# AV multiplied by rounded parts and rests in three passes; the sample's row of Q summed on VectorE

### Which function is being tuned?

```python
def layer_prompt(x, mem, l, p):
    ...
    h = rmsnorm(x, g_norm[l])
    a_u, a_v, a_z, b_q, b_k, b_v, b_gd, b_z, c_q, c_z, gl = split_proj(h, w_in[l])
    a_u, a_v = jax.nn.gelu(a_u), jax.nn.gelu(a_v)
    vn = layernorm(a_v, ln_v_g[l], ln_v_b[l]).reshape(Bn, T // CHUNK_A, CHUNK_A, A_HEADS, A_HEAD_DIM)
    s = spatial_mix(vn, w_s[l], b_s[l], CHUNK_A).reshape(Bn, T, A_WIDTH)
    out_a = a_u * s * jax.nn.silu(a_z)
    q, k, v, g = gla_prep(b_q, b_k, b_v, b_gd, w_g_up[l], b_g[l])
    o, S = gla_chunked(q, k, v, g)
    out_b = gla_out(o, gn_g[l], b_z, x.dtype)
    mk, mv = mem_kv(mem, g_mem[l], w_mem_kv[l])
    out_c = cross_attn(c_q, mk, mv) * jax.nn.silu(c_z)
    x = x + merge(gl, b_gate[l], (out_a, out_b, out_c), w_branch[l], w_out[l])
    return x, S, mk, mv
```

### What was edited?

AV's weights and its 128 token columns are each split into a rounded part and a rest. ScalarE makes the rounded parts (1024 wide per unit, two units ahead, in two slots of `w_hi`), GpSimd the rests, and TensorE makes three passes of full 128x128 by 128x512 products in place of the strips. An AV chunk's slot is free for the next load once its rests are made. MV's rests move from VectorE to GpSimd. Two loads of GpSimd's queue come behind these in its order. For Q, VectorE sums the sample's row while it waits behind K's last unit, one set of matmuls joins it, and the strips of the sample's row go.

```diff
+def late_parts(name, n):
+
+    return PT_PARTS + 3 * (n // 2) + (n % 2 + 1 if name == "AV" else 3)
...
+SUMS_BEHIND = {("K", 3): (("Q", 0), ("Q", 1), ("Q", 2), ("Q", 3)), ("Q", 2): (("BZ", 0), ("BZ", 1), ("BZ", 2)), ("BZ", 1): (("BZ", 3),), ("BZ", 2): (("BZ", 4), ("BZ", 5)),
...
+                    elif UNITS[last][0] == "AV":
+                        sp.wait_ge(lo_done, late_parts(*UNITS[last]))
...
+            def chunk_low(n):
+
+                u = AT["AV", n]
+                pool.wait_ge(hi_done, late_parts("AV", n))
+                w = raw[:, u // 2 % RAW_SLOTS, :].rearrange("p (h k c) -> p h k c", h=2, c=HALF)[:, :, n % 2, :]
+                hi, low = (p[:, 1 + n % 2, :].rearrange("p (h c) -> p h c", h=2) for p in (w_hi, w_lo))
+                G.tensor_tensor(low, w, f32(hi), ALU.subtract).then_inc(lo_done, 1)
...
+            def slice_low(c):
+
+                u = AT["MV", 2 * c]
+                pool.wait_ge(hi_done, late_parts("MV", 2 * c))
+                src = raw[:, u // 2 % RAW_SLOTS, 0:UNIT].rearrange("p (k c) -> p k c", k=2)[:, :, 0:P]
+                hi, low = (p[:, 0, c * 2 * P:(c + 1) * 2 * P].rearrange("p (k c) -> p k c", k=2) for p in (w_hi, w_lo))
+                G.tensor_tensor(low, src, f32(hi), ALU.subtract).then_inc(lo_done, 1)
...
+            pool.wait_ge(sem("x_hi"), KT + 1)
+            for part, low in enumerate((xc_lo_a, xc_lo_b)):
+                four = slice(part * KT // 2, (part + 1) * KT // 2)
+                G.tensor_tensor(low[:, :, :], xo[:, four, :], f32(xc_hi[:, four, :]), ALU.subtract).then_inc(sem("x_lo"), 1)
+            pool.wait_ge(lo_done, PT_PARTS)
+            for n in range(2):
+                chunk_low(n)
             pool.wait_ge(sem("rows_done"), TURNS + KT // 2)
             pool.dma_start(lng, lng_in.broadcast_to([P, D])).then_inc(sem("ln_loaded"), 16)
             pool.dma_start(lnb, lnb_in.broadcast_to([P, D])).then_inc(sem("ln_loaded"), 16)
+
+            for c in range(KT // 2):
+                slice_low(c)
+                if c < KT // 2 - 1:
+                    chunk_low(2 * c + 2)
+                    chunk_low(2 * c + 3)
...
+            def own_high():
+
+                act.wait_ge(sem("p_turned"), 1)
+                A(xc_hi[:, :, :], xo[:, :, :], ACT.Copy).then_inc(sem("x_hi"), 1)
+
+            def chunk_high(n):
+
+                u = AT["AV", n]
+                act.wait_ge(w_loaded[u // 2 % RAW_SLOTS], 16 * (u // 2 // RAW_SLOTS + 1))
+                if n < 2:
+                    act.wait_ge(unit_done, AT["MK", KT - 1] + 1)
+                else:
+                    act.wait_ge(unit_done, AT["AV", n - 2] + 1)
+                w = raw[:, u // 2 % RAW_SLOTS, :].rearrange("p (h k c) -> p h k c", h=2, c=HALF)[:, :, n % 2, :]
+                A(w_hi[:, 1 + n % 2, :].rearrange("p (h c) -> p h c", h=2), w, ACT.Copy).then_inc(hi_done, 1)
...
+                for pair in WEIGHED.get((name, n), ()):
+                    weighed_out(pair)
+                if name == "PB" and n == 5:
+                    chunk_high(0)
+                    chunk_high(1)
                 if name == "AV" and n % 2:
                     slice_high(n // 2)
+                    if n < KT - 1:
+                        chunk_high(n + 1)
+                        chunk_high(n + 2)
...
-                    prompt_rows(0, slice(0, MEM), [xo[:, k, OWN:2 * OWN]] * 2, [w[:, kk, half * MEM:(half + 1) * MEM] for half in range(2)],
-                                k == 0, k == KT - 1)
-                    ins = sample_rows(1, slice(0, P), [xs[:, k, :]] * STRIPS, [w[:, kk, q * P:(q + 1) * P] for q in range(STRIPS)],
+                    ins = prompt_rows(0, slice(0, MEM), [xo[:, k, OWN:2 * OWN]] * 2, [w[:, kk, half * MEM:(half + 1) * MEM] for half in range(2)],
...
             def chunk_rows(n):
 
-                u = AT["AV", n]
-                w = raw[:, u // 2 % RAW_SLOTS, :].rearrange("p (h k c) -> p h k c", h=2, c=HALF)[:, :, n % 2, :]
+                hi, low = (p[:, 1 + n % 2, :] for p in (w_hi, w_lo))
+                xc_lo = (xc_lo_a, xc_lo_b)[n // (KT // 2)][:, n % (KT // 2), :]
                 start, stop = n == 0, n == KT - 1
                 if start:
                     pe.wait_ge(sem("rows_read"), TURNS + KT // 2)
+                    pe.wait_ge(sem("x_lo"), KT + 2)
+                pe.wait_ge(lo_done, late_parts("AV", n))
                 ins = None
-                for half in range(2):
-                    ins = sample_rows(4 + half, slice(0, HALF), [xo[:, n, q * REP:(q + 1) * REP] for q in range(STRIPS)],
-                                      [w[:, half, :]] * STRIPS, start, stop)
+                for part, (x, w) in enumerate(((xc_lo, hi), (xc_hi[:, n, :], hi), (xc_hi[:, n, :], low))):
+                    for half in range(2):
+                        ins = MM(ps[:, 4 + half, :], x, w[:, half * HALF:(half + 1) * HALF], start=start and part == 0, stop=stop and part == 2,
+                                 skip_group_check=True)
                 return ins
...
+            def query_row_add(n):
+
+                u = AT["Q", n]
+                w = raw[:, u // 2 % RAW_SLOTS, n % 2 * UNIT:(n % 2 + 1) * UNIT].rearrange("p (k c) -> p k c", c=HALF)
+                sums = row_sum["Q"]
+                dve.wait_ge(w_loaded[u // 2 % RAW_SLOTS], 16 * (u // 2 // RAW_SLOTS + 1))
+                if n == 0:
+                    dve.wait_ge(sem("xo_ready"), 8)
+                    link(V.tensor_scalar(sums, w[:, 0, :], xs[:, 0, 0:1], None, ALU.mult))
+                else:
+                    dve.wait_ge(row_summed, n)
+                    link(V.scalar_tensor_tensor(out=sums, in0=w[:, 0, :], scalar=xs[:, 2 * n, 0:1], in1=sums, op0=ALU.mult, op1=ALU.add))
+                V.scalar_tensor_tensor(out=sums, in0=w[:, 1, :], scalar=xs[:, 2 * n + 1, 0:1], in1=sums, op0=ALU.mult,
+                                       op1=ALU.add).then_inc(row_summed, 1)
...
-            def slice_low(c):
-
-                u = AT["MV", 2 * c]
-                dve.wait_ge(hi_done, SPLITS[NUNITS] + MT + c + 1)
-                src = raw[:, u // 2 % RAW_SLOTS, 0:UNIT].rearrange("p (k c) -> p k c", k=2)[:, :, 0:P]
-                hi, low = (p[:, 0, c * 2 * P:(c + 1) * 2 * P].rearrange("p (k c) -> p k c", k=2) for p in (w_hi, w_lo))
-                V.tensor_tensor(low, src, f32(hi), ALU.subtract).then_inc(lo_done, 1)
```

More of the change, by code:

```diff
@@ L84 @@
 RAW_SLOTS, UNIT_SLOTS, AHEAD = 7, 3, 4
-ROW_SUMMED = ("BZ", "CZ", "V", "GB", "AZ", "AU", "PB", "AV", "GC", "GA", "PC")
-SUMS_BEHIND = {("Q", 2): (("BZ", 0), ("BZ", 1), ("BZ", 2)), ("BZ", 1): (("BZ", 3),), ("BZ", 2): (("BZ", 4), ("BZ", 5)),
+PT_PARTS = SPLITS[NUNITS] + MT
+def late_parts(name, n):
+    return PT_PARTS + 3 * (n // 2) + (n % 2 + 1 if name == "AV" else 3)
+ROW_SUMMED = ("Q", "BZ", "CZ", "V", "GB", "AZ", "AU", "PB", "AV", "GC", "GA", "PC")
+SUMS_BEHIND = {("K", 3): (("Q", 0), ("Q", 1), ("Q", 2), ("Q", 3)), ("Q", 2): (("BZ", 0), ("BZ", 1), ("BZ", 2)), ("BZ", 1): (("BZ", 3),), ("BZ", 2): (("BZ", 4), ("BZ", 5)),
                ("CZ", 2): (("V", 0),), ("CZ", 3): (("V", 1),), ("CZ", 4): (("V", 2),), ("CZ", 5): (("V", 3),), ("CZ", 6): (("V", 4),),
@@ L94 @@
 SUMMED = {name: tuple(range(KT)) for name in ROW_SUMMED}
-SUMMED["BZ"], SUMMED["GA"] = tuple(range(6)), tuple(range(5))
+SUMMED["Q"], SUMMED["BZ"], SUMMED["GA"] = tuple(range(KT // 2)), tuple(range(6)), tuple(range(5))
 PLACED = [unit for units in SUMS_BEHIND.values() for unit in units]
@@ L101 @@
     ROW_UNITS += [AT[unit] for unit in SUMS_BEHIND.get(_unit, ())]
-JOINED = {("CQ", 1): "BZ", ("V", 1): "CZ", ("GB", 0): "V", ("AZ", 7): "GB", ("MK", 6): "AZ", ("PB", 7): "AU", ("AV", 0): "PB", ("GC", 7): "AV", ("GA", 0): "GC", ("PC", 0): "GA", ("PA", 4): "PC"}
+JOINED = {("Q", 3): "Q", ("CQ", 1): "BZ", ("V", 1): "CZ", ("GB", 0): "V", ("AZ", 7): "GB", ("MK", 6): "AZ", ("PB", 7): "AU", ("AV", 0): "PB", ("GC", 7): "AV", ("GA", 0): "GC", ("PC", 0): "GA", ("PA", 4): "PC"}
 GATES = {"GA": 0, "GB": 1, "GC": 2}
@@ L176, in bass_rows_step @@
         M_B = 4 * D + AH * OWN
-        ((mkv,), (_, rows_hi, _, bias, gate_left, _), (xg_hi, xg_lo)) = overlay(
+        ((mkv,), (_, rows_hi, _, bias, gate_left, xc_hi, xc_lo_a, _), (xg_hi, xg_lo)) = overlay(
             [("mkv", [P, 2 * KT * XW], F32)],
             [("ahead_rows_hi", [P, 2 * D], F32), ("rows_hi", [P, MT, D], F32R), ("ahead_bias", [P, M_B - 4 * D], F32), ("bias", [P, QW], F32R), ("gate_left", [P, 2, 3, P], F32R),
-             ("behind_bias", [P, 2 * KT * XW - M_B - D], F32)],
+             ("xc_hi", [P, KT, P], F32R), ("xc_lo_a", [P, KT // 2, P], F32R), ("behind_xc", [P, 2 * KT * XW - M_B - D - 3 * KT // 2 * P], F32)],
             [("xg_hi", [P, KT, XW], F32R), ("xg_lo", [P, KT, XW], F32R)])
@@ L225, in bass_rows_step @@
         gf, xres_sb, yrow = (ra[:, A_VC + i * WIDE:A_VC + (i + 1) * WIDE] for i in range(3))
+        scz = sb("scz", [P, WIDE])
         late_sum, later_sum = ra[:, A_AT + 2 * QW:A_AT + 2 * QW + D], ra[:, A_KC + WIDE:A_KC + WIDE + D]
```

(30 more changed lines are left out.)

### Where does the old version spend its time?

One profiled execution on the slowest core, in us unless ns is written; L12 is line 12 of the kernel. 1 busy time (PEld: TensorE's weight loads), 2 busy tenths in 40 slices (PEclk: granted clock), 3 DMA queues, 4 the chain that ended last, 5 costly groups with the idle time before them and its releaser, 6 DMA issues.

```text
span 289.2 us, 6357 instructions; the slowest of 8 cores (285.6 to 289.2 us)
## 1 busy us (share of the span) xinstructions
PE 278.2 (96%) x2726; PEld 168.1 (58%) x2726; DVE 196.8 (68%) x275; ACT 107.7 (37%) x182; POOL 42.5 (15%) x78
## 2 busy tenths in 40 slices
PE   8699999999999979899999999999999999999993
PEld 8699987333568845576594843643333343445551
DVE  0476803989985687999977259977955259894313
ACT  2568032889422286520618442150000144310022
POOL 0378006404020050101000000045000000000000
PEclk9998899988899998998999998998888899888897
DMA  6999999999999999999996574999999999999701
GB/s 146 275 349 324 307 273 319 228 345 340 338 312 307 343 328 331 343 359 317 341 315 242 219 261 152 308 331 313 310 361 339 337 346 314 311 302 341 290 2 37
DMA packets 21060, 84.28 MB, mean 291 GB/s; under 512 B 2636, under 2 KB 2680, under 8 KB 18984
## 3 DMA queue, kind: packets, MB, share of 16 engines
q1 hardware_dynamic: 17768, 73.57, 78.1%
q0 software_dynamic: 3184, 10.18, 11.0%
q10 hardware_dynamic: 80, 0.13, 0.1%
HBM read 82.75 MB, written 1.12 MB: 290 GB/s over the span
## 4 chain that ended last, share of the span: by engine, by line
PE 78%; DMA 17%; DVE 2%; issue 1%; ACT 1%; SPq 0%; DVEq 0%; ACTq 0%
PE ps L803 35%; PE ps L791 21%; PE ps L811 13%; DMA raw<-in_w_V 10%; DMA raw<-in_w_MK 4%; DMA ra<-in_xt 3%; PE ps L1215 1%; PE ps L1083 1%; PE ps L1060 1%; PE ps L1167 1%; PE ps L1310 1%; PE ps L850 0%; DVE mkv L1394 0%; DVE early L1394 0%; DVE ra L1394 0%
## 5 line engine op out<-in xcount | busy, mean ns | idle before, releaser
L803 PE MATMUL ps<-raw,xo 128*32 128x512 f32 (+1 forms) x576 | 74.9, 619 | 0.7 <-ACT mkv L667 0.7
L1394 DVE SCALAR_TENSOR_TENSOR ra<-raw,xs,ra 128x1024 f32<-128x1024 f32 x32 | 41.1, 1283 | 7.1 <-DMA raw<-in_w_GC 4.7
L803 PE MATMUL ps<-raw,turned 128*32 128x256 f32 (+1 forms) x384 | 35.9, 504 | 0.0
L803 PEld LDWEIGHTS ps<-raw,xo 128*32 128x32 f32 x576 | 17.0, 114 | 23.1 <-issue 18.4
L791 PE MATMUL ps<-mem_lo,w_hi 128*128 128x256 f32 x72 | 22.6, 313 | 0.2 <-DVE w_lo L1543 0.2
L1394 DVE SCALAR_TENSOR_TENSOR early<-raw,xs,early 128x1024 f32<-128x1024 f32 x14 | 18.0, 1284 | 6.4 <-DMA raw<-in_w_V 5.6
L803 PEld LDWEIGHTS ps<-raw,turned 128*32 128x32 f32 x384 | 13.2, 119 | 15.3 <-issue 8.5
L1359 DVE TENSOR_TENSOR w_lo<-raw,w_hi 128x1024 fp32r<-128x1024 f32 x12 | 14.6, 1220 | 10.6 <-ACT w_hi L470 10.6
L791 PE MATMUL ps<-mem_hi,w_lo 128*128 128x256 f32 x72 | 20.9, 290 | 0.0
L791 PE MATMUL ps<-mem_hi,w_hi 128*128 128x256 f32 x72 | 20.9, 290 | 0.0
L803 PE MATMUL ps<-raw,mkv 128*32 128x256 f32 (+1 forms) x320 | 19.6, 391 | 0.6 <-ACT mkv L537 0.6
(11 more groups left out here) (329 smaller groups left out, 483.1 us busy)
## 6 DMA issues: line engine op xcount, KB each, us to landing
raw<-in_w_BZ SPq DMA_DIRECT2D x4, 1024.0 KB, 36.0
raw<-in_w_CQ SPq DMA_DIRECT2D x4, 1024.0 KB, 17.3
raw<-in_w_CZ SPq DMA_DIRECT2D x4, 1024.0 KB, 17.1
raw<-in_w_V SPq DMA_DIRECT2D x4, 1024.0 KB, 25.1
raw<-in_w_GB SPq DMA_DIRECT2D x4, 1024.0 KB, 13.6
raw<-in_w_AZ SPq DMA_DIRECT2D x4, 1024.0 KB, 12.2
raw<-in_w_MK SPq DMA_DIRECT2D x4, 1024.0 KB, 11.3
raw<-in_w_AU SPq DMA_DIRECT2D x4, 1024.0 KB, 8.6
```

The costliest lines, as they stand in the source:

```text
L803: ins = MM(ps[r0:r0 + REP, b, cols], left[half][:, part * REP:(part + 1) * REP], right[half], start=start, stop=stop, skip_group_check=True)
L1394: V.scalar_tensor_tensor(out=sums, in0=w, scalar=x, in1=sums, op0=ALU.mult, op1=ALU.add).then_inc(row_summed, 1)
```

### How fast was the old version?

| | before |
|---|---|
| median of 3 runs (lowest to highest) | 290.12 us (289.93 to 291.94) |
| profiled execution | 291.03 us, span 289.2 us on the slowest core |
| PE, VectorE, ScalarE, GpSimd busy | 278.2, 196.8, 107.7, 42.5 us |
| mean DMA rate over the span | 291 GB/s |
| window 38 to 51 us (Q): PE busy, DMA share, GB/s | 13.00 us, 1.02, 302 |
| window 74 to 116 us (CQ to V): PE busy, DMA share, GB/s | 40.50 us, 1.00, 326 |
| window 160 to 193 us (AU and PB): PE busy, DMA share, GB/s | 33.00 us, 0.75, 245 |
| AV's four pairs of units start | 193.82, 205.10, 215.02, 224.94 us |
| last load of PA issued; PA's four loads, issue to landing | 252.79 us; 7.3 to 12.2 us |
| last load of OUT issued; the pass that reads it starts | 268.20 us; 276.09 us |

### Did it help?

Change in run time: +1.2%.

The changed kernel took 294.78 us (median of 4 runs, 294.3 to 295.05) against 290.77 us for the kernel before (median of 4 runs): a ratio of 1.0117, 95% interval 1.0078 to 1.0155. Taken again on another chip it was 295.01 against 291.28 us, 1.0102 (1.0063 to 1.0141). The forecast of 285.6 us was on the wrong side. The times are medians of all executions, the ratios and intervals compare only those in the faster of the chip's two states, so a ratio can differ a little from the quotient of two times.

A forecast was written before the change was run, and what follows sets the result against it. The prediction took TensorE to bound the kernel where AV runs: AV's three passes save 5.1 us, minus 0.6 for late data and startup, with nothing for Q, gives 4.5 us and 285.6 us, in a range of 283.2 to 288.6 us.

The forecast's parts named there:

- The cost of the three passes: In AV, six rounded products of 512 columns at an estimated 0.244 us each take 1.46 us a unit, against 2.10.
- nearer 4: AV's whole saving in us if the clock stays at 0.82 instead of that of the memory keys.
- the 5.1 us: AV's whole saving on TensorE: 0.64 us less a unit, over eight units.
- TensorE bounds the kernel there: In AV, MV and GC TensorE is busy 41.76 of 42 us; AV's 16.8 us are all on the path.
- margins of about 5 us: PA's and OUT's loads have about that margin before TensorE reads them, so most of the gain passes.
- late data and startup: Loads that can't all come sooner and a startup wait of some tenths take 0.6 us off the gain.
- The rests keep up: GpSimd's rests in AV: up to 3.8 us a unit, two with MV's slice 8.6 us, just fitting a round of 8.7.
- Q gives nothing: Q's strips leave perhaps 1 us of path, counted as nothing because loads set the pace up to the memory keys.
- The other side: GpSimd's subtractions, slowed by VectorE's sums, take 5 us a unit: 294 us; chance 0.06 for slower by over 1%.

### Why was the prediction wrong?

**The cause.** The change makes TensorE faster where the kernel has no use for it, and VectorE slower where it has. Without GpSimd's wide subtractions, but with the three passes, it took 292.46 us, level with the kernel before at 291.28 us (1.0013, 0.9978 to 1.0047); the whole change took 295.01 us on that chip (1.0102). So waiting for loads took back the whole gain, and the subtractions added 2.55 us (0.9%). That they did so mostly by holding VectorE up is read from the chain that ended last and from runs on another chip; how the 2.55 us divide between VectorE's late sums and TensorE's waits for the rests (0 to 3.7 us on the eight cores, 0 to 2.0 with the subtractions cut short) was not measured.

**The cost of the three passes: right for a clock of 1.00, but the saving was taken across two clocks.** I put six rounded products of 512 columns at 1.46 us a unit, from products half as wide; two units took 2.94 us, 1.47 each, where two took 4.20 us in strips. But the products that I measured by, and the changed stage, ran at a granted clock of 1.00, the strips at 0.81. At 1.00 two units in strips took 3.43 us (on another chip, in the kernel before with half of one block's bytes), and at 0.81 two units in three passes took 3.37 us (on a chip that granted 0.81). So at one clock four pairs save 2.0 us (at 1.00) or 3.3 us (at 0.81, where I had said nearer 4); the rest of the 5.1 us is the clock, and whether the change raised it the runs don't tell.

**TensorE bounds the kernel there: half right, and the step that took the gain away.** It was busy 41.76 of 42 us, but the loads were busy as well (a share of 0.99), and their end came hardly earlier. I held that PA and OUT had margins of about 5 us before TensorE reads them, and took 0.6 us off the gain for late data and startup together. For OUT that was wrong even on the core that I read: its loads were moving until close to 274 us, and the pass that reads the last of them starts at 276.09, some 2 us later:

```profile
271.00:274.00 3.00, 3.00 (x53) 1.46 (x44) 0.85 (x2) 0.00 (x0) 0.00 (x0) 0.87 0.81 339
274.00:277.00 3.00, 3.00 (x58) 1.81 (x58) 0.00 (x0) 1.87 (x3) 0.00 (x0) 1.00 0.00 0
```

On six of the eight cores TensorE already waited for loads in the last blocks before the change, 0.6 to 2.9 us, most on core 4:

```profile
L803 PE MATMUL ps<-raw,turned 128*32 128x256 f32 (+1 forms) x384 | 34.2, 484 | 2.9 <-DMA raw<-in_w_PA 2.9
```

With the three passes and subtractions cut to 32 columns it waited 7.4 to 10.1 us for the last four blocks of weights, on all eight. Halving one block's bytes made the kernel before faster by 1.1% (0.9816 to 0.997), and the one with the three passes and short subtractions no faster than that (0.9913, 0.9874 to 0.9953). And on a chip that granted a clock of about 0.985 the kernel before took 295.11 us, no less than the 291.28 us on one that granted about 0.93, though these chips may differ in more than the clock.

**The rests keep up: right in itself, as far as was tried.** GpSimd took 2.96 us a unit beside VectorE and TensorE waited 2.7 us for it in all, on the core profiled. With VectorE's sums cut to 32 columns and the rests whole, the kernel was 0.6% faster than the one before (0.9895 to 0.9979, on the chip on which that one took 301.95 us), as with the rests cut (0.9891 to 0.9987): at the clock of 0.81 granted there the rests' own length is harmless.

**The term that was missing: VectorE held up by GpSimd.** I asked whether VectorE would slow GpSimd, and not the reverse. A sum of two operands took 1.28 us alone and 3.22 us beside a subtraction; two of each took 6.6 us together. So VectorE was busy 40.24 of 42 us in place of 25.18, its sums freed the weights' slots late, and the DMA rate in that window fell from 334 to 282 GB/s on the slowest cores (from a mean of 325 to 297 over the eight cores). Eight such subtractions put into the kernel before, for nobody to read, cost 2.3% (1.0162 to 1.0299) on a chip on which that kernel took 301.95 us; most of that was one wait of 5.1 us of TensorE for a late result of VectorE and a lower granted clock behind it (0.62 and 0.69, from 0.81). The change with its rests made by VectorE itself was 0.7% faster than the kernel before there (0.9891 to 0.9975). The Trainium skill has this in its page "SBUF — State Buffer", section "Who interferes with whom": a VectorE instruction with two inputs in SBUF contends with a GpSimd instruction that reads SBUF, and the one that comes second waits for the whole of the other. The trace agrees: 3.22 us is the 1.28 us of the sum and 1.94 us of waiting.

**Q gives nothing: right.** Its part alone took 291.83 against 291.28 us (0.9973 to 1.0051).

**The other side.** I gave it 294 us, by GpSimd slowed to 5 us a unit. The time came, the mechanism did not, so that it came is chance: GpSimd took 3 us, and the harm ran through VectorE and its slots.

### What carries over to other kernels?

Before TensorE's time is counted as gain, look on all cores, not only the slowest one, for waits on loads in the stages that follow: with the DMA share near 0.99 from the changed stage almost to the last load, time saved turned into waiting here. Compare the cost of old and new at one granted clock: 4.20 against 2.94 us was 3.43 against 2.94 at the same one. Work moved to GpSimd is not free for VectorE when both read two operands from SBUF: add its length to VectorE's own in the stage, as if VectorE did it, and look at what VectorE's results release. An idle copy of the work put into the old kernel tests that alone, though not its size: a single wait and a change of clock can dominate it.

### What did the runs show of the hardware?

- GpSimd and VectorE took turns: in 6.6 us two 128x1024 subtractions and two 128x1024 sums. The wait stands in the records as a longer sum (3.22 us), not as idle time.
- The granted clock in the changed stage was 1.00 on the core profiled; before, with TensorE busy 41.76 of 42 us and AV in strips, it was 0.82. With short rests it was 1.00 too, so the other blocks in that stage ran faster as well, and that gain was lost to the loads with the rest. On the second chip it was 0.81 with the three passes too, so they don't set it by themselves.
- Two AV units in strips took 3.43 us at a granted clock of 1.00 and 4.20 us at 0.81; in three passes 2.94 and 3.37 us.
- In the kernel before with idle subtractions TensorE stood 5.1 us, and the granted clock was 0.62 and 0.69 in the windows 210 to 215 and 215 to 225 us, from 0.81 before it and again after.
- With the three passes and short subtractions the DMA queues were as busy as before (a share of 1.00 to 1.02 on the eight cores, 0.99 to 1.01 before), but moved 312 GB/s from 193 to 235 us in the mean of the cores, where the kernel before moved 325. Over 42 us that is 0.5 MB, some 1.6 us of loading. Why, the runs don't tell; the small loads of g_final and of the residual had moved from 193 to 199 us to 222 to 228 us, but that they are the reason wasn't tried.
